# A transformer block in fp32: another order of the opening instructions (turning of x, first weight splits, modulation sums)

## The edit

The diff changes order only. The first three `w_in` pieces are loaded after `w_mod` pieces 1, 3 and 10, where it was 9, 11 and 14, and their low parts are made one piece later each. TensorE turns x before it makes the first modulation sum. ScalarE splits the first two weights before it copies the turned blocks, where it split three behind them. VectorE makes the reciprocal roots and the diagonal ahead of piece 3, where it was piece 8, and takes the vectors behind piece 5, where it was piece 2.

```diff
-LOAD_AFTER = {9: 0, 11: 1, 14: 2, 20: 3, 23: 4, 26: 5, 30: 6, 38: 7, 42: 8, 45: 9, 48: 10, 52: 11, 55: 12, 58: 13, 61: 14}
-SPLIT_AFTER = {12: 0, 14: 1, 17: 2, 24: 3, 27: 4, 30: 5, 34: 6, 43: 7, 46: 8, 49: 9, 52: 10, 56: 11, 59: 12, 62: 13}
+LOAD_AFTER = {1: 0, 3: 1, 10: 2, 20: 3, 23: 4, 26: 5, 30: 6, 38: 7, 42: 8, 45: 9, 48: 10, 52: 11, 55: 12, 58: 13, 61: 14}
+SPLIT_AFTER = {13: 0, 15: 1, 18: 2, 24: 3, 27: 4, 30: 5, 34: 6, 43: 7, 46: 8, 49: 9, 52: 10, 56: 11, 59: 12, 62: 13}
@@ TensorE
-            mod_sum(0, SC1_SUMS)
-
             pe.wait_ge(xn_ready, TT)
             for kb in range(KT):
...
                 t.then_inc(x_turned, 1)
+            mod_sum(0, SC1_SUMS)
             mod_sum(1, SH1_SUMS)
@@ ScalarE
             A_(rms, ssq, ACT.Sqrt, scale=1.0 / D, bias=eps_c).then_inc(root_ready, 1)
-            for kb in range(KT):
-                act.wait_ge(x_turned, kb + 1)
-                act.copy(xT[:, kb, :], TURN_BANKS[kb % 2]).then_inc(xT_ready, 1)
-
...
+            split_start(0, 1)
+            for kb in range(KT):
+                act.wait_ge(x_turned, kb + 1)
+                act.copy(xT[:, kb, :], TURN_BANKS[kb % 2]).then_inc(xT_ready, 1)
             act.wait_ge(xT_ready, KT)
-            split_start(0, 1, 2)
+            split_start(2)
             modulate_chunk(0)
@@ VectorE, in the loop over the pieces j
-                if j == 8:
+                if j == 3:
                     dve.wait_ge(root_ready, 1)
                     dve.reciprocal(rms, rms).then_inc(rms_ready, 1)
...
                 for half in range(2):
                     mod_start(j, half)
-                if j == 2:
+                if j == 5:
                     take_vectors()
```

## The program it belongs to

```python
mod = jax.nn.silu(c) @ w_mod[l] + b_mod[l]          # 2048 -> 6 x 2048
sh1, sc1, g1, sh2, sc2, g2 = jnp.split(mod[:, None, :], N_MOD, axis=-1)

h = rms_norm(x, pre_mix_norm[l]) * (1.0 + sc1) + sh1
proj = h @ w_in[l]
q_a, k_a, v_a, f_b, q_b, i_b, g_b, gate_a, gate_b = jnp.split(proj, split_idx, axis=-1)
...                                                  # attention, HGRN2, w_out
h = rms_norm(x, pre_ffn_norm[l]) * (1.0 + sc2) + sh2
y = conv_ffn(h, w_ffn_up[l], ffn_conv_w[l], ffn_conv_b[l], w_ffn_down[l])
x = x + g2 * rms_norm(y, post_ffn_norm[l])
```

## The kernel as it stood

| | before |
|---|---|
| time, median of 3 runs | 2916.72 us (2915.55 to 2918.77) |
| profiled execution | 2918.05 us, span 2916.3 us |
| TensorE busy | 2822.4 us (97%) |
| VectorE busy | 1478.6 us (51%) |
| ScalarE busy | 1012.3 us (35%) |
| DMA | 379.56 MB, mean 130 GB/s; 325 and 321 GB/s in the first two fortieths of the span |
| TensorE in the first fortieth | 4 tenths busy, 9 tenths from then on |

### Its profile

One profiled execution on the slowest core, in us unless ns is written; L12 is line 12 of the kernel. 1 busy time (PEld: TensorE's weight loads), 2 busy tenths in 40 slices (PEclk: granted clock), 3 DMA queues, 4 the chain that ended last, 5 costly groups with the idle time before them and its releaser, 6 DMA issues.

```text
span 2916.3 us, 36603 instructions
## 1 busy us (share of the span) xinstructions
PE 2822.4 (97%) x13213; PEld 2357.6 (81%) x13213; DVE 1478.6 (51%) x2011; ACT 1012.3 (35%) x1315; POOL 36.6 (1%) x74
## 2 busy tenths in 40 slices
PE   4999999999899999999979999999999999999997
PEld 4788888888788888878868888888888887888886
DVE  5957777777866666652253333333333333334334
ACT  4344444444422222232253333333333332223222
POOL 0030000000000000000000000000000000000000
PEclk8999999999899999999989999999999999999999
DMA  9942222223477777773333333333333334323222
GB/s 325 321 111 80 80 78 76 77 79 90 145 217 211 216 216 214 216 243 101 94 129 94 95 99 93 100 94 95 99 93 100 94 97 147 101 93 98 97 94 100
DMA packets 451694, 379.56 MB, mean 130 GB/s; under 512 B 20251, under 2 KB 376866, under 8 KB 448816
## 3 DMA queue, kind: packets, MB, share of 16 engines
q1 hardware_dynamic: 438624, 357.61, 40.1%
q0 software_dynamic: 3104, 16.93, 1.6%
q10 hardware_dynamic: 9904, 4.26, 0.6%
HBM read 368.25 MB, written 10.50 MB: 130 GB/s over the span
## 4 chain that ended last, share of the span: by engine, by line
PE 94%; DVE 3%; issue 1%; ACT 1%; DMA 1%; SPq 0%; DVEq 0%; ACTq 0%
PE acc_bank L480 24%; PE acc_bank L482 24%; PE acc_bank L481 24%; PE two_banks L480 2%; PE two_banks L482 2%; PE two_banks L481 2%; PE bank_pb L480 1%; PE bank_tb L480 1%; PE bank_pb L481 1%; PE bank_pb L482 1%; PE bank_tb L482 1%; PE bank_ta L482 1%; PE bank_tb L481 1%; PE bank_ta L481 1%; PE bank_ta L480 1%
## 5 line engine op out<-in xcount | busy, mean ns | idle before, releaser
L456 DVE TENSOR_TENSOR w_lo<-raw,w_hi 128x1024 fp32r<-128x1024 f32 x466 | 570.2, 1224 | 1249.4 <-ACT w_hi L450 1249.3
L450 ACT CAST w_hi<-raw 128x1024 fp32r<-128x1024 f32 x466 | 489.9, 1052 | 1488.0 <-PE acc_bank L482 973.2
L480 PE MATMUL acc_bank<-h_hi,w_hi 128*128 128x512 f32 x2500 | 983.2, 393 | 5.6 <-DVE h_lo L1288 5.6
L482 PE MATMUL acc_bank<-h_hi,w_lo 128*128 128x512 f32 x2500 | 974.9, 390 | 0.0
L481 PE MATMUL acc_bank<-h_lo,w_hi 128*128 128x512 f32 x2500 | 974.4, 390 | 0.0
L480 PEld LDWEIGHTS acc_bank<-h_hi,w_hi 128*128 128x128 f32 x2500 | 470.5, 188 | 100.5 <-issue 5.6
L482 PEld LDWEIGHTS acc_bank<-h_hi,w_lo 128*128 128x128 f32 x2500 | 470.1, 188 | 98.9
L481 PEld LDWEIGHTS acc_bank<-h_lo,w_hi 128*128 128x128 f32 x2500 | 470.6, 188 | 95.2
L1274 DVE SCALAR_TENSOR_TENSOR acc<-raw,csil,acc 128x512 f32<-128x512 f32 x240 | 180.1, 750 | 12.5 <-DMA raw<-in_w_mod_dram 6.1
L480 PE MATMUL acc_bank<-w_hi,a_hi 128*128 128x512 f32 x258 | 100.5, 389 | 2.8 <-DVE w_lo L456 2.8
L480 PE MATMUL acc_bank<-o_hi,w_hi 128*128 128x512 f32 x256 | 102.2, 399 | 0.8 <-DVE w_lo L456 0.8
(11 more groups left out here) (374 smaller groups left out, 3184.3 us busy)
## 6 DMA issues: line engine op xcount, KB each, us to landing
raw<-in_w_ffn_up_dram SPq DMA_DIRECT2D x172, 512.0 KB, 3.8
raw<-in_w_in_dram SPq DMA_DIRECT2D x148, 512.0 KB, 4.1
raw<-in_w_mod_dram SPq DMA_DIRECT2D x128, 512.0 KB, 4.4
raw<-in_w_ffn_down_dram SPq DMA_DIRECT2D x86, 512.0 KB, 3.7
mods_low<-in_w_mod_dram SPq DMA_DIRECT2D x32, 512.0 KB, 6.3
raw<-in_w_out_dram SPq DMA_DIRECT2D x32, 512.0 KB, 3.8
mods_hi<-in_w_mod_dram SPq DMA_DIRECT2D x16, 512.0 KB, 8.1
mods_lo<-in_w_mod_dram SPq DMA_DIRECT2D x16, 512.0 KB, 8.0
```

Of the source, the lines that this page charges most:

```text
L450: act.copy(w_pair(g)[0][:], raw[n % RAW][:]).then_inc(hi_ready, 1)
L456: dve.tensor_tensor(w_l[:], raw[n % RAW][:], w_h[:].bitcast(F32), ALU.subtract).then_inc(lo_ready, 1)
L480: pe.matmul(o, stat[0], mov[0], start=start, stop=False)
L482: return pe.matmul(o, stat[1], mov[0], start=False, stop=stop)
```

## Forecast, written ahead of the run

The prediction took VectorE as the bound, closely followed by its transfers. Removing the 13.0 us wait, minus 1.4 for one more load, gave 11.6; taking off 0.6 for small waits left 11 us less: 2905.5 us, between 2902.5 and 2911.5.

## Measured

The edit hardly moved the run time (-0.36%).

The changed kernel takes 2906.38 us (median, 2905.8 to 2908.19) against 2917.31 us before (2915.34 to 2919.03) in the same comparison. The ratio is 0.9964, 95% interval 0.9955 to 0.9973: 10.9 us less. Its profiled execution took 2907.6 us, with a span of 2905.9 us against 2916.3.

The account below looks back on a forecast made before the run.

Parts of the forecast that it names:

- VectorE, done with piece 12 at 37.7 us, stands still for 13.04 us, and this wait goes: In the opening, VectorE's wait for the first weight's high part: all 13.04 us were to go.
- It goes because the two weights are split before the copies: On ScalarE in the opening: two weights split before the turned blocks are copied, so VectorE's 13.04 us wait goes.
- One more transfer ahead of piece 12 costs 1.4 us: One more weight loaded ahead of piece 12 was to bring that piece 1.4 us later, at 37.8 us.
- the 0.6 us taken off for small waits: In the opening, small new waits, with piece 16 waiting for the first sum after the turns: 0.6 us off the gain.
- Sixteen turned blocks take 17.3 us as before and end near 42: TensorE's turning of x was to begin near 23.5 us, take the old 17.3 us and end near 42.
- The first product near 55, the second product that waits near 83: VectorE's later work moves forward by 11.6 us, so TensorE's first wait ends near 55 us, its second near 83.
- The transfers just keep ahead: At 1.4 us each, pieces for the second stretch land by about 77 us; some 2 us of slack near piece 32.
- The strongest way to slower: Transfers limit, second wait stays at 94.33, TensorE resumes at low clock: 5 us later, 2922 us; slower had chance 0.03.

Follow-up runs that it names:

- the swap alone: The kernel before with one edit, x turned ahead of the first modulation sum, the roots still before piece 8: 2914.70 us, ratio 0.9993.

## Looking back

### Why the prediction was right, and where its account was too simple

The main cause. Before, VectorE stood still for 13.04 us, from 37.8 to 50.8 us, because the first weight's high part stood on ScalarE behind sixteen copies of turned blocks of x, which ended at 49.7 us. VectorE sets the pace of the opening (from 50.84 to 60 us it had no idle time at all), and the transfers behind it fell to 139 GB/s, as their queue waited 13.3 us for VectorE to free a slot. The change ends that wait; TensorE's first product with the first weight comes at 55.06 us instead of 66.39, and from there to the end the kernel runs nearly as before, only earlier. The time fell from 2917.31 to 2906.38 us.

The forecast was 2905.5 us, 11.2 us under the 2916.72 us known then; measured were 10.9 us less. A piece is one of the 64 blocks of `w_mod` that VectorE works through, counted from 0. The steps:

- *VectorE, done with piece 12 at 37.7 us, stands still for 13.04 us, and this wait goes.* It does go (piece 12 was done at 37.8 us): after the change no idle time stands ahead of the first low part. That this wait sets the time is shown by making it shorter by degrees. With x merely turned ahead of the first modulation sum it was 9.59 us, and the first product came 3.27 us earlier; with the turning early and the weights loaded and split as late as before it was 3.74 us, and the product came 10.07 us earlier.
- *It goes because the two weights are split before the copies.* As an account of the gain this was too simple. The early turning alone (roots, diagonal and turning moved forward, weights loaded and split as before) took 2906.30 us, the same as the full change. The early weights alone (two weights loaded and split early, turning as before) took 2909.25 us. Either one removes most of the wait; the earlier turning does it by ending the copies 10 us sooner. What is left for the early weights in the full change is the rest of 3.74 us, and they pay for most of it themselves with the transfers they put ahead: VectorE's waits for w_mod pieces from piece 2 on are 1.31, 0.32, 1.50 and 0.53 us, together 3.66 us, against 1.28 us with the turning alone. Piece 16 starts at 46.06 us with the weights early too and at 47.03 with the turning alone. In time the two kernels cannot be told apart (intervals of about a tenth of a per cent on each side).
- *One more transfer ahead of piece 12 costs 1.4 us.* About right: the waits for w_mod pieces were 2.00 us before and 3.66 after, 1.66 us more. Piece 0 itself came 0.38 us later in the profiled execution (17.18 for 16.80 us); with the early weights alone it came at 16.76, so this is not the early loads' doing, and its cause stays open. 13.04 - 1.66 - 0.38 = 11.00, and piece 16 moved from 57.09 to 46.06 us, by 11.03. The forecast was 11.6, and 11.0 with the 0.6 us taken off for small waits. That the two agree so closely is partly luck: the small wait that was given as the reason, of piece 16 for the first sum, did not occur, and a later piece 0 (0.38 us) and 0.26 us more of waits for transfers took its place.
- *Sixteen turned blocks take 17.3 us as before and end near 42.* The start at 23.5 and the 17.3 us add up to 40.8, not to 42. They took 16.3 us, from 23.64 to 39.9, as two of them ran at a slow pace (2.07 and 1.57 us a block, later ones 1.1) where three did before. It was not on the path: the first sum was done at 41.6 us, over 4 us before piece 16 needed it.
- *The first product near 55, the second product that waits near 83.* These are TensorE's first product with the first weight and the one after its next wait. Measured 55.06 and 83.39, for 66.39 and 94.33 before. The reason given for the second, that VectorE's work as a whole moves forward, holds only to within a microsecond. VectorE waits 0.82 us at 77.83 us for a modulation sum that TensorE makes between its products (0.42 us before), so here TensorE's own work sets the distance between the two products: 28.33 us after, 27.94 before. The trace shows why it grew: at the lower clock, 0.43 us from start to start instead of 0.23, ran the first thirteen products, where before it was eleven. Two products at 0.2 us more are the 0.4 us lost between the first release and the second.
- *The transfers just keep ahead.* They do: VectorE has no wait for one of the opening's w_mod pieces after 39.81 us, and the rates stay at 369 to 387 GB/s from 20 to 120 us.

The strongest way to slower that was named, the transfers becoming the limit so that the second wait stays at 94.33 us, did not come about. What can take the gain away is another thing. In the changed kernel with only the first three loads put back behind pieces 9, 11 and 14, ScalarE waited 9.93 and 3.02 us for the two weights, TensorE stood 10.23 us in the turning, and the kernel took 2913.70 us: most of the gain is lost.

TensorE's clock fell in both waits. Windows of the changed kernel around the first (window, length, busy of PE, PEld, DVE, ACT, POOL, PEclk, DMA share, GB/s):

```profile
41.60:45.00 3.40, 0.00 (x0) 0.00 (x0) 3.40 (x6) 0.00 (x1) 0.00 (x0) 0.80 1.05 387
45.00:55.00 10.00, 3.58 (x16) 3.49 (x16) 9.96 (x19) 4.25 (x7) 0.00 (x0) 0.50 1.07 371
```

While TensorE stood still from 41.6 to 45 us the granted clock averaged 0.80. From 45 to 55 us, where TensorE made only the second modulation sum (3.58 us busy), it was 0.50, the lower of its two levels, 1.2 GHz. In the second wait, from 80 to 83.4 us, it averaged 0.67, and 0.50 in the 3.6 us behind it. The first thirteen products after the first wait start 0.43 us apart (the first two 0.56), later ones 0.23. The Trainium skill, "TensorE: Matmul & The Clock Gate", section "Wait — 56ns, not 53.3ns?", gives 426.7 ns from start to start for 512 columns at 1.2 GHz and 215.7 at 2.4; the slow rows here agree with the first, and the fast ones, at 0.226 us (twelve starts in 2.49 us, from 73.23 to 75.72 us), are a little longer than the second, where the measurement decides. The wait before the first product exists before and after the change alike, so all of this cost but the two slow products is no part of the difference.

### What to carry to other kernels

When an in-order engine stands between two consumers, look at what it does ahead of the item that the bottleneck engine waits for: here a one-microsecond split waited behind sixteen copies that nobody needed yet. Two reorderings that attack the same wait do not add up; take each alone before paying for both, and price what each brings along. An early load pushes back the pieces behind it, here by some 1.4 us, an estimate from the kernel before, where piece 12 came 19.6 us after piece 0 as the fourteenth transfer behind it. An operation moved forward on an in-order engine must have its data moved forward too: the same early splits with late loads cost 7.3 us. And read what such a change is worth where it acts: far behind it, the clock made 2.3 us of difference between two executions.

### What the runs showed of the hardware that was not expected

TensorE's first turned blocks run at half pace although the granted clock reads 1.00. Windows of the kernel before (window, length, busy of PE, PEld, DVE, ACT, POOL, PEclk, DMA share, GB/s):

```profile
32.00:37.00 5.00, 5.00 (x25) 5.00 (x25) 3.00 (x5) 1.17 (x2) 0.00 (x0) 1.00 1.05 387
37.00:42.00 5.00, 5.00 (x46) 5.00 (x45) 0.81 (x2) 3.11 (x6) 0.00 (x0) 1.00 1.10 353
```

25 products of 128 columns fit into the first 5 us and 46 into the second, at the same reading of 1.00. With the splits early and the loads late, TensorE stood still for 10.23 us in the middle of the turning, and the next three blocks ran at the slow pace again (2.08, 1.91 and 1.80 us), with the clock column at 1.00 from 30 to 50 us. Where the pace of the instructions and the clock column differ this early in a span, the instructions are the better witness. How long the half pace lasts is not fixed either: in the turning it covered three blocks before, two in the changed kernel and two with the swap alone.

The same short wait does not always bring the lower clock. TensorE waits some 1.5 us near 1280 us in every one of these kernels. Behind this wait the products started 0.43 us apart in the kernel before, and 0.23 us apart in the traces of the early weights alone and of the late loads. From this wait to one of 14.42 us near 1470 us TensorE took 191.4 us before and 189.1 in these two, with the same waits at both ends, so 2.3 us came from the clock. In the trace of the early weights alone 1.6 us of lead were lost again between 2431 us and the end. Why the clock fell in one execution and not in the other, no run here shows.
